# In-projection of two token mixers' chunks taken in pairs: 512-column matmuls for four of five token tiles

## The chip, the cores and the metric

One core of one Trainium2 chip. The metric is the device time of one execution of the kernel, in microseconds (us), as the median of several runs.

## What is computed

One layer of a streaming encoder, for a prompt of 512 tokens and 8 streams of 16 new tokens each: 640 rows, five tiles of 128. The input is normalised and modulated and then multiplied with one wide matrix, and the columns of the product feed three recurrent branches, which a gated merge and a feed-forward part follow.

```python
IN_SPLITS = (SSD_INNER, SSD_CONV_DIM, SSD_HEADS, GLA_HEADS * GLA_DK, GLA_HEADS * GLA_DK,
             GLA_HEADS * GLA_DV, GLA_HEADS * GLA_DV, GLA_RANK, ML_HEADS * ML_DK, ML_HEADS * ML_DK,
             ML_INNER, ML_HEADS, ML_HEADS, ML_INNER, 3 * D_MODEL)
h = _rmsnorm(x, p['g_pre_mix']) * (1.0 + sc1) + sh1          # (640, 1024)
(z, xbc, dt_raw, gq, gk, gv, gr, glr, mq, mk, mv, mi, mf, mo, br) = jnp.split(h @ p['w_in'], idx, axis=-1)
y_a = _group_rmsnorm((ssd(xbc, dt_raw) + xs * d) * silu(z))   # SSD branch
y_b = _group_rmsnorm(gla(gq, gk, gv, glr)) * silu(gr)         # gated linear attention
y_c = _group_rmsnorm(sigmoid(mo + b_o) * mlstm(mq, mk, mv, mi, mf))
merged = sum(sigmoid(br + b)[i] * (y_i @ w_i)); x = x + g1 * _rmsnorm(merged @ w_out)
x = x + g2 * _rmsnorm((silu(h2 @ w_gate) * (h2 @ w_up)) @ w_down)
```

(The last six lines are shortened.) The columns z, gv, gr, mv and mo are 1024 wide each; these are the ones that the change is about.

## The kernel before

**Chunks and units.** The class `Projection` takes the columns of the matrix in chunks of 256 (`CW`). A chunk is 1 MB of weights, all 1024 input channels (8 tiles of 128, index k) by 256 columns. A channel-major chunk (CM: conv, small, gq, mq, br and the merge) puts the weights on the stationary side and 320 rows of activations through, in 4 units. A token-major chunk (TM: z, gv, gr, mv, mo, four of each, and the last projection) has the activations of one token tile as the stationary 128x128 block and the 256 weight columns as the moving operand, in 5 units, one for each token tile. A unit of either kind is 24 matmuls into one PSUM bank: for each of 8 k the three products lo x hi, hi x lo and hi x hi of operands split in two parts (L452 to L454 in a CM unit, L459 to L461 in a TM unit). Units alternate between two banks of `acc`.

**The split.** The raw weights land in one of two buffers (`raw[:, s]`, the slot s alternates by chunk). ACT makes the high part of half a chunk (four k) by a copy with rounding (`split_hi`, L370), and DVE the low part by a subtraction (`split_lo`, L379). Each chunk has two such halves. A chunk has the hi and lo buffers of its slot, so they can be written again only when the last unit of the chunk two places earlier is through. `tabulate` puts the first half in the unit after that, and the second one unit later, or both in the same where the chunk is needed by then. PE waits at a chunk's first unit for both lo halves (`lo_done`).

**Evictions.** A unit of gv or mv is copied from PSUM to `tm_out` by ACT (L503); of z and gr ACT makes the tanh (L505) and DVE multiplies (L562), which gives silu; for mo DVE adds the bias and ACT makes the tanh a unit later. Then ACT's queue stores the 128x256 tile to a buffer in memory (`pm`, L549), from a ring of four places.

**The order.** Each engine walks the same list, `plan`. An entry is a unit of the projection, or a step of a stage: convolution, SSD, GLA, mLSTM, merge. The function `spread` deals a stage's steps evenly over a range of units, and `lead` leaves the units ahead of a stage free for what the stage must load. So between two units of 24 matmuls PE has one to a few short steps of a branch, and ACT and DVE have the same steps between their evictions and splits, in order. In a unit, ACT and DVE do the splits first and the eviction behind them. SSD runs beside z, gq and gv, GLA beside gr, mq and mv, and mLSTM beside mo and br.

Lines of the steps that are named further on: the SSD step is L1387, L158 and L1404 on PE (L1404 waits for L1238 on DVE) and L1313 to L1248 on DVE; SSD's last part is L1482, L1494 and L1502 on PE with L1353 on DVE. GLA opens with L1844 on PE, L1787 on DVE and L1655 and L1657 on ACT, five of each; then come five L1661 on ACT (with the load of another function table ahead) and five L1791 on DVE, and L1879 and L1885 on PE, of which L1885 needs the last of the DVE ones. Then follow levels of L1894 on PE, L1674 on ACT and L1740, L1757 and L1760 on DVE.

## Time and profile before

| | us |
|---|---|
| median of 3 runs (1736.05 to 1737.77) | 1736.09 |
| the profiled execution | 1737.6 |
| its span in the profile | 1735.8 |
| PE busy in the span | 1689.9 (97%) |
| DVE busy | 1015.9 (59%) |
| ACT busy | 644.9 (37%) |

PE's matmuls are pipelined: each is listed with its whole duration, and the next is issued before it ends, so the pitch between two starts is the cost of one, not the duration. In the rows of the timelines the number behind the start is the duration, and a bracket tells for how long the engine stood idle ahead of the row and what ended that.

### The profile page before, as it was taken

The page shows a single profiled execution, that of the slowest core. Times are in us where ns is not written, and L with a number is a line of the kernel's source. Part 1 is how long each engine was busy: PE and PEld are TensorE (multiplying, and loading weights), DVE is VectorE, ACT ScalarE, POOL GpSimd, SP SyncE. Part 2 cuts the span into 40 slices and gives each one's busy share as a digit, 9 for nine tenths or more (in the row PEclk, how much of TensorE's full clock was granted, in tenths as well). Part 3 has the DMA queues.
Part 4 walks back from the last instruction along what each step waited for, and adds up shares of the span by engine and source line. Part 5 has one row for each costly group of instructions (what it writes and reads, how often), then busy time and mean ns, then how long its engine had stood idle before and what let it go on. Part 6 is the DMA issues. An engine that isn't in the chain of part 4 may idle for free.

```text
span 1735.8 us, 30744 instructions
## 1 busy us (share of the span) xinstructions
PE 1689.9 (97%) x12016; PEld 1582.5 (91%) x12016; DVE 1015.9 (59%) x1878; ACT 644.9 (37%) x1336; POOL 85.9 (5%) x160
## 2 busy tenths in 40 slices
PE   5999999999999999999999999999999999999997
PEld 4779998899999998999998899999999999999996
DVE  3745347744656654434443444455667788878886
ACT  4433334433433332233333443322443343343342
POOL 0000000000222220000000000000010000000001
PEclk8999999999999999999999999999999999999999
DMA  9862332575533336744456856445341223233324
GB/s 342 283 236 74 117 112 88 163 226 172 185 130 130 106 126 223 244 150 151 139 162 204 259 176 227 152 155 167 90 134 49 73 74 97 74 97 86 85 74 158
DMA packets 242081, 259.91 MB, mean 150 GB/s; under 512 B 15272, under 2 KB 221032, under 8 KB 239889
## 3 DMA queue, kind: packets, MB, share of 16 engines
q1 hardware_dynamic: 213550, 228.88, 41.5%
q10 hardware_dynamic: 28386, 29.06, 4.9%
q8 instruction: 96, 1.57, 0.4%
q14 instruction: 49, 0.39, 0.1%
HBM read 196.73 MB, written 61.17 MB: 149 GB/s over the span
## 4 chain that ended last, share of the span: by engine, by line
PE 57%; issue 30%; PEld 4%; DVE 3%; ACT 1%; DMA 1%; DVEq 1%; SPq 1%; POOLq 0%; POOL 0%; ACTq 0%; PEldq 0%
PE pj_acc L452 10%; PE pj_acc L454 9%; PE pj_acc L453 9%; PE pj_acc L459 5%; PE pj_acc L460 5%; PE pj_acc L461 5%; PE mx L1894 2%; PEld pj_acc L454 1%; PEld pj_acc L452 1%; PEld pj_acc L453 1%; PE mx L2382 1%; PE mx L2373 1%; PE mx L2428 1%; DMA hd_w<-in_w_ada 1%; PE mx L2653 1%
## 5 line engine op out<-in xcount | busy, mean ns | idle before, releaser
L452 PE MATMUL pj_acc<-pj_act_hi,pj_lo 128*128 128x320 f32 x1176 | 379.6, 323 | 3.2 <-DVE pj_act_lo L808 1.4
L454 PE MATMUL pj_acc<-pj_act_hi,pj_hi 128*128 128x320 f32 x1176 | 364.0, 310 | 0.0
L453 PE MATMUL pj_acc<-pj_act_lo,pj_hi 128*128 128x320 f32 x1176 | 363.8, 309 | 0.0
L459 PE MATMUL pj_acc<-pj_lo,pj_act_hi 128*128 128x256 f32 x880 | 254.7, 289 | 1.2 <-DVE pj_lo L379 0.7
L460 PE MATMUL pj_acc<-pj_hi,pj_act_lo 128*128 128x256 f32 x880 | 248.8, 283 | 0.0
L461 PE MATMUL pj_acc<-pj_hi,pj_act_hi 128*128 128x256 f32 x880 | 248.8, 283 | 0.0
L452 PEld LDWEIGHTS pj_acc<-pj_act_hi,pj_lo 128*128 128x128 f32 x1176 | 221.6, 188 | 25.1 <-issue 21.6
L453 PEld LDWEIGHTS pj_acc<-pj_act_lo,pj_hi 128*128 128x128 f32 x1176 | 221.7, 189 | 3.8 <-issue 3.4
L454 PEld LDWEIGHTS pj_acc<-pj_act_hi,pj_hi 128*128 128x128 f32 x1176 | 221.4, 188 | 0.0
L379 DVE TENSOR_TENSOR pj_lo<-pj_raw,pj_hi 128x1024 fp32r<-128x1024 f32 (+1 forms) x136 | 165.5, 1221 | 73.5 <-ACT pj_hi L370 69.8
L459 PEld LDWEIGHTS pj_acc<-pj_lo,pj_act_hi 128*128 128x128 f32 x880 | 168.4, 191 | 11.6 <-issue 10.4
L460 PEld LDWEIGHTS pj_acc<-pj_hi,pj_act_lo 128*128 128x128 f32 x880 | 168.5, 191 | 0.6 <-issue 0.5
L461 PEld LDWEIGHTS pj_acc<-pj_hi,pj_act_hi 128*128 128x128 f32 x880 | 168.4, 191 | 0.0
L370 ACT ACTIVATE pj_hi<-pj_raw 128x1024 fp32r<-128x1024 f32 (+1 forms) x136 | 141.7, 1052 | 40.1 <-PE pj_acc L454 30.4
L406 ACT ACTIVATE pj_hi<-pj_raw 128x512 fp32r<-128x512 f32 (+1 forms) x136 | 92.1, 698 | 152.2 <-PE mx L3084 81.2
L413 DVE TENSOR_TENSOR pj_lo<-pj_raw,pj_hi 128x512 fp32r<-128x512 f32 (+1 forms) x136 | 103.6, 774 | 17.5 <-ACT pj_hi L406 13.3
L3017 PE MATMUL mx<-ff_t_hi,pj_lo 128*128 128x320 f32 x304 | 94.0, 309 | 0.3 <-issue 0.3
L3019 PE MATMUL mx<-ff_t_hi,pj_hi 128*128 128x320 f32 x304 | 93.9, 309 | 0.0
L3018 PE MATMUL mx<-ff_t_lo,pj_hi 128*128 128x320 f32 x304 | 93.9, 309 | 0.0
L452 PE MATMUL pj_acc<-mg_yt_hi,pj_lo 128*128 128x320 f32 x256 | 79.6, 311 | 1.0 <-DVE mg_yt_lo L2683 1.0
L453 PE MATMUL pj_acc<-mg_yt_lo,pj_hi 128*128 128x320 f32 x256 | 79.0, 309 | 0.0
L454 PE MATMUL pj_acc<-mg_yt_hi,pj_hi 128*128 128x320 f32 x256 | 79.0, 309 | 0.0
(431 smaller groups left out, 3126.2 us busy)
## 6 DMA issues: line engine op xcount, KB each, us to landing
pj_raw<-in_w_in SPq DMA_DIRECT2D x50, 1024.0 KB, 5.6
ar_w<-in_w_ada SPq DMA_DIRECT2D x16, 1024.0 KB, 7.2
pm<-pj_tm_out ACTq DMA_DIRECT2D x100, 128.0 KB, 2.8
pj_raw<-in_w_ffn_gate SPq DMA_DIRECT2D x22, 512.0 KB, 4.0
pj_raw<-in_w_ffn_up SPq DMA_DIRECT2D x22, 512.0 KB, 5.4
pj_raw<-in_w_ffn_down SPq DMA_DIRECT2D x11, 1024.0 KB, 5.0
hd_w<-in_w_ada SPq DMA_DIRECT2D x16, 512.0 KB, 11.7
pt<-pj_cm_out ACTq DMA_DIRECT2D x48, 160.0 KB, 2.2
```

The source lines that it names most:

```text
L370: self.nc.scalar.activation(hi[:, k, 0:w], raw[:, k, 0:w], ACT.Copy).then_inc(self.hi_done, 1)
L379: self.nc.vector.tensor_tensor(lo[:, k, 0:w], raw[:, k, 0:w], hi[:, k, 0:w].bitcast(F32), ALU.subtract).then_inc(self.lo_done, 1)
L413: self.nc.vector.tensor_tensor(self.block(self.lo, n, q), self.block_source(n, q), self.block(self.hi, n, q).bitcast(F32), ALU.subtract).t ...
L452: nc.tensor.matmul(out, lo[:, k, col], ahi[:, k, tok], start=(k == 0), stop=False)
L453: nc.tensor.matmul(out, hi[:, k, col], alo[:, k, tok], start=False, stop=False)
L454: last = nc.tensor.matmul(out, hi[:, k, col], ahi[:, k, tok], start=False, stop=(k == KT - 1))
L459: nc.tensor.matmul(out, ahi[:, k, tok], lo[:, k], start=(k == 0), stop=False)
L460: nc.tensor.matmul(out, alo[:, k, tok], hi[:, k], start=False, stop=False)
L461: last = nc.tensor.matmul(out, ahi[:, k, tok], hi[:, k], start=False, stop=(k == KT - 1))
L3017: nc.tensor.matmul(out, wlo[:, k], ahi[:, k], start=(k == 0), stop=False)
L3018: nc.tensor.matmul(out, whi[:, k], alo[:, k], start=False, stop=False)
L3019: last = nc.tensor.matmul(out, whi[:, k], ahi[:, k], start=False, stop=(k == 3))
```

## The change

Two neighbouring chunks of z, gv, gr, mv or mo make a pair: the first (in slot 1) is the one with the higher columns, and the second, its `mate` (slot 0), the one with the lower. Token tile 0 is multiplied for each alone, as before. For tiles 1 to 4 there is one wide unit for both: 24 matmuls whose moving operand is the 256 columns of slot 0 and the 256 of slot 1, so 512 columns into one bank. The units of a pair are, in order: tile 0 of the first chunk, the four wide units, tile 0 of the mate. What took 10 units takes 6. The matmuls on these columns go from 100 units of 24 with 256 columns to 20 of 24 with 256 and 40 of 24 with 512.

- A wide unit counts as two entries of the plan, the first four k and ("rest") the last four, so the stages' steps stand at half units too; ACT and DVE evict at the second.
- The split of a chunk follows from `tabulate` as before, whose rule gives both halves in one unit: those of the next pair's first chunk stand in the unit of the mate's tile 0, those of the next mate in the unit after it.
- PE waits for a token-major chunk's lo halves one by one, the second only ahead of its fifth k (`weights_in`); a wide unit waits for the mate's.
- Wide units are evicted as 128x512 and stored as 256 KB; the ring has three places of 512 columns in place of four of 256.

The order on DVE at the first gv chunk. In it L1262 to L1248 are the end of an SSD step (L1310 to L1296 after) and L379 (L396 after) is the lo half of the second gv chunk, or the mate. Before:

```order
L1262 TENSOR_TENSOR ss_state<-ss_state,ss_sm 128x512
L1265 TENSOR_TENSOR ss_state<-ss_state,mx 128x512 [waits mx_shared57]
L1245 TENSOR_TENSOR ss_y<-ss_y,ss_xd 128x512
L1248 TENSOR_TENSOR ss_y<-ss_y,ss_z 128x512 [waits mx_shared59]
L379 TENSOR_TENSOR pj_lo<-pj_raw,pj_hi 128x1024 [waits pj_hi_done]
L1231 TENSOR_TENSOR ss_w<-ss_w,mx 128x512 [waits mx_shared50,mx_shared28]
L1256 TENSOR_TENSOR ss_y<-mx,ss_sm 128x512 [waits mx_shared54]
L1272 TENSOR_SCALAR ss_y<-ss_y,ss_sq 128x512 [waits mx_shared60]
L1272 TENSOR_SCALAR ss_y<-ss_y,ss_sq 128x512
L379 TENSOR_TENSOR pj_lo<-pj_raw,pj_hi 128x1024 [waits pj_hi_done]
```

After:

```order
L1310 TENSOR_TENSOR ss_state<-ss_state,ss_sm 128x512
L1313 TENSOR_TENSOR ss_state<-ss_state,mx 128x512 [waits mx_shared57]
L1293 TENSOR_TENSOR ss_y<-ss_y,ss_xd 128x512
L1296 TENSOR_TENSOR ss_y<-ss_y,ss_z 128x512 [waits mx_shared59]
L396 TENSOR_TENSOR pj_lo<-pj_raw,pj_hi 128x1024 [waits pj_hi_done] x2
L1279 TENSOR_TENSOR ss_w<-ss_w,mx 128x512 [waits mx_shared50,mx_shared28]
L1304 TENSOR_TENSOR ss_y<-mx,ss_sm 128x512 [waits mx_shared54]
L1320 TENSOR_SCALAR ss_y<-ss_y,ss_sq 128x512 [waits mx_shared60]
L1320 TENSOR_SCALAR ss_y<-ss_y,ss_sq 128x512
```

Both lo halves stand now behind the same SSD step, where the second stood behind the next one.

The order on ACT between the second and third gr chunk, where GLA opens. L505 (L548 after) is the tanh of the eviction, L1655 and L1657 (L1703 and L1705) and L1661 (L1709) are GLA's, and L370 (L387) is the hi half of the next chunk. Before:

```order
L505 ACTIVATE pj_tm_out<-pj_acc 128x256 [waits pj_tm_stored3,pj_acc_full]
L1655 ACTIVATE gl_s_in<-gl_la 128x512 [waits mx_opening0]
L1657 ACTIVATE gl_s_in<-gl_s_in 128x512
L549 DMA pm<-pj_tm_out 128x256 [waits pj_read0]
L505 ACTIVATE pj_tm_out<-pj_acc 128x256 [waits pj_tm_stored0,pj_acc_full]
L1661 ACT_TABLE_LOAD
L1661 ACTIVATE gl_s_in<-gl_s_in 128x512 x5
L549 DMA pm<-pj_tm_out 128x256 [waits pj_read1]
L505 ACT_TABLE_LOAD [waits pj_tm_stored1]
L505 ACTIVATE pj_tm_out<-pj_acc 128x256 [waits pj_acc_full]
L370 ACTIVATE pj_hi<-pj_raw 128x1024 [waits pj_acc_full,pj_loaded0]
```

After:

```order
L548 ACTIVATE pj_tm_out<-pj_acc 128x512 [waits pj_tm_stored1,pj_acc_full]
L1703 ACTIVATE gl_s_in<-gl_la 128x512 [waits mx_opening0]
L1705 ACTIVATE gl_s_in<-gl_s_in 128x512
L387 ACTIVATE pj_hi<-pj_raw 128x1024 [waits pj_acc_full,pj_loaded1]
L387 ACTIVATE pj_hi<-pj_raw 128x1024
L593 DMA pm<-pj_tm_out 128x512 [waits pj_read1]
L548 ACTIVATE pj_tm_out<-pj_acc 128x256 [waits pj_tm_stored2,pj_acc_full]
L1709 ACT_TABLE_LOAD
L1709 ACTIVATE gl_s_in<-gl_s_in 128x512 x5
L387 ACTIVATE pj_hi<-pj_raw 128x1024 [waits pj_acc_full,pj_loaded0]
L387 ACTIVATE pj_hi<-pj_raw 128x1024
```

The hi halves of the next pair's first chunk stand now between the last L1705 and the table load, and those of its mate right behind the five L1709, ahead of the next eviction.

The core of the diff (the ring and the evictions, `slots` in the calls for the stages behind GLA, and the loops of the engines change in the same manner):

```diff
@@ -242,19 +242,35 @@
         self.hi = m.sb("hi", [P, 2, KT, CW], F32R)
         self.lo = m.sb("lo", [P, 2, KT, CW], F32R)
         self.acc = m.ps("acc", [P, 2, 512])
-        self.tm_out = m.sb("tm_out", [P, self.RING, CW])
+        self.tm_out = m.sb("tm_out", [P, self.WIDE_RING, 2 * CW])
         self.cm_out = m.sb("cm_out", [P, self.RING, HALF])
         self.hi_done, self.lo_done, self.acc_full = E("hi_done"), E("lo_done"), E("acc_full")
         self.loaded = [E("loaded%d" % s) for s in range(4)]
         self.read = [E("read%d" % b) for b in range(2)]
         self.opening_read = E("opening_read")
         self.tanh_done, self.biased = E("tanh_done"), E("biased")
-        self.tm_stored = [E("tm_stored%d" % r) for r in range(self.RING)]
+        self.tm_stored = [E("tm_stored%d" % r) for r in range(self.WIDE_RING)]
         self.cm_stored = [E("cm_stored%d" % r) for r in range(self.RING)]
         self.tabulate()
 
     def how(self, u):
         return self.chunks[self.units[u][0]].how
+
+    def wide(self, u):
+
+        n, x = self.units[u]
+        return self.chunks[n].mate is not None and x > 0
+
+    def part(self, stage, u):
+        return (1 if stage else 0) if self.wide(u) else None
+
+    def span(self, u):
+
+        c = self.chunks[self.units[u][0]]
+        return (self.chunks[c.mate].dst, 2 * CW) if self.wide(u) else (c.dst, CW)
+
+    def tm_slot(self, u):
+        return self.tm_out[:, self.ring[u] % self.WIDE_RING, 0:self.span(u)[1]]
 
     def tabulate(self):
 
@@ -264,8 +280,9 @@
         seen, tm, cm, used = {}, 0, 0, [0] * 8
         for u, (n, x) in enumerate(self.units):
             how = self.chunks[n].how
-            self.first[n] = u if self.first[n] is None else self.first[n]
-            self.final[n] = u
+            for own in (n, self.chunks[n].mate) if self.wide(u) else (n,):
+                self.first[own] = u if self.first[own] is None else self.first[own]
+                self.final[own] = u
             self.nth.append(seen.get(how, 0))
             seen[how] = self.nth[-1] + 1
             self.ring.append(cm if how in self.CM else tm if how in self.TM else None)
@@ -420,16 +437,24 @@
     def unit_out(self, n, x):
         return self.out(self.first[n] + x)[:, 0:HALF]
 
-    def multiply(self, pe, u):
+    def weights_in(self, pe, u, k):
+
+        n = self.units[u][0]
+        own = self.chunks[n].mate if self.wide(u) else n
+        if u == self.first[own] and k % 4 == 0:
+            pe.wait_ge(self.lo_done, self.index[own, k // 4] + 1)
+
+    def multiply(self, pe, u, part=None):
+
         nc = self.nc
         n, x = self.units[u]
         c = self.chunks[n]
         hi, lo = self.buffers(n)[1:] if c.how not in ("wino", "down") else (None, None)
         if c.how == "wino":
             pe.wait_ge(self.lo_done, self.index[n, x] + 1)
-        elif u == self.first[n]:
+        elif u == self.first[n] and c.how not in self.TM:
             pe.wait_ge(self.lo_done, self.index[n, self.last_job[n]] + 1)
-        if self.rank[u]:
+        if self.rank[u] and part != 1:
             pe.wait_ge(self.read[self.bank[u]], self.rank[u])
         if c.how == "down":
             return self.ffn.multiply(pe, c.dst, n, x, self.out(u), self.acc_full)
@@ -452,6 +477,20 @@
                 nc.tensor.matmul(out, lo[:, k, col], ahi[:, k, tok], start=(k == 0), stop=False)
                 nc.tensor.matmul(out, hi[:, k, col], alo[:, k, tok], start=False, stop=False)
                 last = nc.tensor.matmul(out, hi[:, k, col], ahi[:, k, tok], start=False, stop=(k == KT - 1))
+        elif c.how in self.TM:
+            tok = slice(x * P, (x + 1) * P)
+            out = self.out(u)[:, 0:self.span(u)[1]]
+            if self.wide(u):
+                assert (self.slot[c.mate], self.slot[n]) == (0, 1)
+                hi, lo = (w[:].rearrange("p s k c -> p k s c") for w in (self.hi, self.lo))
+                out = out.rearrange("p (s c) -> p s c", s=2)
+            for k in range(KT) if part is None else range(4 * part, 4 * part + 4):
+                self.weights_in(pe, u, k)
+                nc.tensor.matmul(out, ahi[:, k, tok], lo[:, k], start=(k == 0), stop=False)
+                nc.tensor.matmul(out, alo[:, k, tok], hi[:, k], start=False, stop=False)
+                last = nc.tensor.matmul(out, ahi[:, k, tok], hi[:, k], start=False, stop=(k == KT - 1))
+            if part == 0:
+                return
         else:
             tok = slice(x * P, (x + 1) * P)
             out = self.out(u)[:, 0:CW]
@@ -546,28 +589,33 @@
             self.evicted(act, u)
             if c.how == "bias_tm":
                 act.wait_ge(self.biased, self.nth[u] + 1)
-            act.dma_start(self.pm[x * P:(x + 1) * P, c.dst:c.dst + CW], self.tm_out[:, r % self.RING, :]
-                          ).then_inc(self.tm_stored[r % self.RING], 16)
-
-    def dve_unit(self, dve, u):
+            dst, width = self.span(u)
+            act.dma_start(self.pm[x * P:(x + 1) * P, dst:dst + width], self.tm_slot(u)
+                          ).then_inc(self.tm_stored[r % self.WIDE_RING], 16)
+
+    def dve_unit(self, dve, u, part=None):
         nc = self.nc
         n, x = self.units[u]
         c = self.chunks[n]
-        for k, q in self.splits[u]:
-            self.split_lo(dve, k, q)
+        if part != 1:
+            for k, q in self.splits[u]:
+                self.split_lo(dve, k, q)
+        if part == 0:
+            return
         acc, read = self.out(u), self.opening_read if u in self.OPENING else self.read[self.bank[u]]
         if c.how == "silu_tm":
-            out = self.tm_out[:, self.ring[u] % self.RING, :]
+            out = self.tm_slot(u)
             dve.wait_ge(self.tanh_done, self.nth[u] + 1)
-            nc.vector.scalar_tensor_tensor(out, out, 1.0, acc[:, 0:CW], ALU.add, ALU.mult).then_inc(read, 1)
+            nc.vector.scalar_tensor_tensor(out, out, 1.0, acc[:, 0:self.span(u)[1]], ALU.add, ALU.mult).then_inc(read, 1)
         elif c.how == "bias_tm":
-            out = self.tm_out[:, self.ring[u] % self.RING, :]
+            out = self.tm_slot(u)
             dve.wait_ge(self.acc_full, u + 1)
             self.ring_free(dve, u)
             if self.nth[u] == 0:
                 dve.wait_ge(self.mo_bias_in, 16)
-            at = c.dst - S_MO
-            nc.vector.tensor_tensor(out, acc[:, 0:CW], self.mo_bias[:, at:at + CW], ALU.add).then_inc(read, 1)
+            dst, width = self.span(u)
+            at = dst - S_MO
+            nc.vector.tensor_tensor(out, acc[:, 0:width], self.mo_bias[:, at:at + width], ALU.add).then_inc(read, 1)
         elif c.how == "merge":
             self.dve_late(dve, u - 1)
             dve.wait_ge(self.acc_full, u + 1)
@@ -3315,25 +3363,29 @@
             plan.append((ada, ada.STEPS[u - 3]))
     n_conv = sum(s is conv for s, _ in plan)
     rest = conv.STEPS[n_conv:]
-    for k, s in enumerate(rest):
-        plan += [(None, u_z + k), (conv, s)]
+
+    def slots(start, stop):
+        return [(part, u) for u in range(start, stop) for part in ((None, "rest") if proj.wide(u) else (None,))]
+
+    opened = slots(u_z, u_qk + 2)
+    for s in rest:
+        plan += [opened.pop(0), (conv, s)]
     plan.append((small, small.STEPS[0]))
-    u_ssd = u_z + len(rest)
     split = ssd.STEPS.index(("b", 0, 0)) + 1
-    spread(plan, ssd, ssd.STEPS[:split], range(u_ssd, u_qk + 2))
-    spread(plan, ssd, ssd.STEPS[split:], range(u_qk + 2, u_gr - 1))
-    lead(plan, gla, range(u_gr - 1, u_gr + 4))
-    spread(plan, gla, gla.STEPS, range(u_gr + 4, u_mo - 1))
+    spread(plan, ssd, ssd.STEPS[:split], opened)
+    spread(plan, ssd, ssd.STEPS[split:], slots(u_qk + 2, u_gr - 1))
+    lead(plan, gla, slots(u_gr - 1, u_gr + 3))
+    spread(plan, gla, gla.STEPS, slots(u_gr + 3, u_mo - 1))
     split = mlstm.STEPS.index(("head", 0, 3)) + 1
-    lead(plan, mlstm, range(u_mo - 1, u_mo + 4))
-    spread(plan, mlstm, mlstm.STEPS[:split], range(u_mo + 4, u_br + 2))
-    spread(plan, mlstm, mlstm.STEPS[split:], range(u_br + 2, u_merge - 12), "wts")
-    lead(plan, merge, range(u_merge - 12, u_merge - 8))
-    spread(plan, merge, merge.STEPS[:NT], range(u_merge - 8, u_merge))
-    spread(plan, merge, merge.STEPS[NT:2 * NT], range(u_merge, u_merge + 14))
-    spread(plan, merge, [], range(u_merge + 14, u_merge + 16))
-    spread(plan, merge, merge.STEPS[2 * NT:], range(u_merge + 16, u_merge + 30))
-    spread(plan, merge, [], range(u_merge + 30, u_out))
+    lead(plan, mlstm, slots(u_mo - 1, u_mo + 3))
+    spread(plan, mlstm, mlstm.STEPS[:split], slots(u_mo + 3, u_br + 2))
+    spread(plan, mlstm, mlstm.STEPS[split:], slots(u_br + 2, u_merge - 12), "wts")
+    lead(plan, merge, slots(u_merge - 12, u_merge - 8))
+    spread(plan, merge, merge.STEPS[:NT], slots(u_merge - 8, u_merge))
+    spread(plan, merge, merge.STEPS[NT:2 * NT], slots(u_merge, u_merge + 14))
+    spread(plan, merge, [], slots(u_merge + 14, u_merge + 16))
+    spread(plan, merge, merge.STEPS[2 * NT:], slots(u_merge + 16, u_merge + 30))
+    spread(plan, merge, [], slots(u_merge + 30, u_out))
     for u in range(u_out, len(proj.units)):
         plan.append((None, u))
         v = u - u_out - 3
@@ -3464,7 +3516,11 @@
                                        ("TM", "copy_tm", C_GV, S_GV, 4), ("TM", "silu_tm", C_GR, S_GR, 4),
                                        ("CM", "copy_cm", C_MQ, R_MQ, 8), ("TM", "copy_tm", C_MV, S_MV, 4),
                                        ("TM", "bias_tm", C_MO, S_MO, 4), ("CM", "gate_cm", C_BR, 0, 12)):
-        chunks += [Chunk(kind, how, [(0, CW, cols(w, col + n * CW))], dst + n * CW) for n in range(count)]
+        for n in range(count):
+            at = (n + 1 - 2 * (n % 2) if kind == "TM" else n) * CW
+            chunks.append(Chunk(kind, how, [(0, CW, cols(w, col + at))], dst + at,
+                                mate=len(chunks) + 1 if kind == "TM" and n % 2 == 0 else None,
+                                units=1 if kind == "TM" and n % 2 else None))
     for name in ("w_br_ssd", "w_br_gla", "w_br_ml"):
         chunks += [Chunk("CM", "merge", [(0, CW, cols(a[name][0], n * CW))], n * CW) for n in range(4)]
     chunks += [Chunk("TM", "out", [(0, CW, cols(a["w_out"][0], n * CW))], n * CW) for n in range(4)]
```

## Rows read from the trace of the kernel before

**Rows 1.** The page: busy us, share of the span and instructions of each engine
```profile
PE 1689.9 (97%) x12016; PEld 1582.5 (91%) x12016; DVE 1015.9 (59%) x1878; ACT 644.9 (37%) x1336; POOL 85.9 (5%) x160
```

**Rows 2.** The page: groups by line: busy us, mean ns | idle before, releaser
```profile
L459 PE MATMUL pj_acc<-pj_lo,pj_act_hi 128*128 128x256 f32 x880 | 254.7, 289 | 1.2 <-DVE pj_lo L379 0.7
L370 ACT ACTIVATE pj_hi<-pj_raw 128x1024 fp32r<-128x1024 f32 (+1 forms) x136 | 141.7, 1052 | 40.1 <-PE pj_acc L454 30.4
```

**Rows 3.** Timeline of ACT, second z chunk: start us, us, engine, line
```profile
173.18 0.38 ACT L505 ACTIVATE pj_tm_out<-pj_acc 128x256 f32<-128x256 f32 x1 [3.28 <-PE pj_acc L461]
...
178.94 0.38 ACT L505 ACTIVATE pj_tm_out<-pj_acc 128x256 f32<-128x256 f32 x1 [2.50 <-PE pj_acc L461]
```

**Rows 4.** Timeline of PE in the feed-forward part, the first and the last of 29 matmuls
```profile
1340.62 0.39 PE L3082 MATMUL mx<-pj_lo,ff_f 128*128 128x512 f32 x1
...
1346.97 0.39 PE L3083 MATMUL pj_acc<-pj_hi,ff_f 128*128 128x512 f32 x1
```

**Rows 5.** Groups of ACT and DVE by form: busy us, mean ns | idle before
```profile
L1215 ACT ACTIVATE ss_s_t<-mx 128x512 f32<-128x512 f32 x16 | 8.3, 605 | 0.2
...
L562 DVE SCALAR_TENSOR_TENSOR pj_tm_out<-pj_tm_out,pj_acc 128x256 f32<-128x256 f32 x40 | 16.8, 420 | 50.7 <-ACT pj_tm_out L505 50.7
L2294 DVE SCALAR_TENSOR_TENSOR ml_c_b<-ml_c_b,ml_dc_all,mx 128x512 f32<-128x512 f32 x24 | 16.3, 743 | 23.6 <-PE mx L2441 23.6
```

**Rows 6.** The page: DMA issues: count, KB each, median us to landing
```profile
pj_raw<-in_w_in SPq DMA_DIRECT2D x50, 1024.0 KB, 5.6
...
pm<-pj_tm_out ACTq DMA_DIRECT2D x100, 128.0 KB, 2.8
```

**Rows 7.** Timelines of PE and of DVE where the z chunks begin
```profile
165.95 0.37 PE L459 MATMUL pj_acc<-pj_lo,pj_act_hi 128*128 128x256 f32 x1
...
169.43 0.47 PE L2576 MATMUL mx<-table,pj_small_cm 40*128 40x40 f32 x5 [0.26 <-DVE pj_tm_out L562]
...
167.70 1.23 DVE L379 TENSOR_TENSOR pj_lo<-pj_raw,pj_hi 128x1024 fp32r<-128x1024 f32 x1
```

**Rows 8.** Timelines of PE and of DVE where the gv chunks begin
```profile
324.54 0.68 PE L459 MATMUL pj_acc<-pj_lo,pj_act_hi 128*128 128x256 f32 x1
...
334.70 1.08 PE L1404 MATMUL mx<-ss_xdt,ss_w 128*128 128x64 f32 x8 [1.20 <-DVE ss_xd L1238]
...
325.54 1.22 DVE L379 TENSOR_TENSOR pj_lo<-pj_raw,pj_hi 128x1024 fp32r<-128x1024 f32 x1
```

**Rows 9.** Timelines of PE and of DVE between the second and third gv chunk
```profile
361.00 1.17 PE L1494 MATMUL mx<-ss_b_b,ss_xt 32*128 32x128 f32 x32
...
367.74 0.36 PE L459 MATMUL pj_acc<-pj_lo,pj_act_hi 128*128 128x256 f32 x1
...
362.24 4.85 DVE L1353 SCALAR_TENSOR_TENSOR kp_x_tm<-kp_x_tm,ss_dec_col,mx 128x128 f32<-128x128 f32 x16 [9.70 <-PE mx L1494]
```

**Rows 10.** Timelines of PE, ACT and DVE where GLA opens, gr chunks
```profile
434.64 1.12 PE L1844 MATMUL mx<-gl_gw,pj_small_cm 16*128 16x512 f32 x2
435.69 0.39 PE L459 MATMUL pj_acc<-pj_lo,pj_act_hi 128*128 128x256 f32 x1
...
438.05 0.63 ACT L1657 ACTIVATE gl_s_in<-gl_s_in 128x512 f32<-128x512 f32 x1
...
439.32 1.28 ACT L1661 ACT_TABLE_LOAD   x1
...
441.27 3.10 DVE L1791 SCALAR_TENSOR_TENSOR gl_la<-gl_la,gl_s_in 128x512 f32<-128x512 f32 x5 [1.57 <-ACT gl_s_in L1661]
```

**Rows 11.** Timelines of PE and of DVE in a later gr chunk
```profile
466.15 1.05 PE L1894 MATMUL mx<-gl_xf 128*128 128x128 f32 x8
...
469.91 1.05 PE L1894 MATMUL mx<-gl_xf 128*128 128x128 f32 x8
...
467.28 0.76 DVE L1740 TENSOR_TENSOR gl_xf<-gl_ex,gl_qk 128x256 f32<-128x256 f32 x2
...
468.95 0.93 DVE L1760 TENSOR_TENSOR gl_att<-gl_att,gl_tmp 128x512 f32<-128x512 f32 x1
```

86 lines of the change are left out of this document (45 added, 41 removed).

## The prediction

> **What bounds the kernel now.** I read the page first: TensorE (PE) is busy 97% of the span, DVE 59%, ACT 37% [rows 1]. So the time is PE's pitch from one matmul to the next, plus the few places where PE waits; work of DVE and ACT costs only where PE has to wait for it. Second, the grouped instructions for what the change touches: the token-major matmuls and the two halves of the split (hi by ACT, 1.05 us a half chunk [rows 2], then lo by DVE, 1.23 us [rows 7]). Third, the timeline of the three engines at each place where a pair begins, because there the change shortens the time between "this buffer is free" and "its new weights are needed". At the 256-column matmuls the kernel before waits for a lo half once, 0.7 us in the whole span [rows 2]: the splits are hidden almost entirely. The profiled execution took 1737.6 us (span 1735.8, the other 1.8 lie around it), 1.5 above the median of the runs; the sum below is made on the profiled span, is a difference, and is applied to the median, 1736.09.
>
> **What it saves.** A matmul of 256 columns is issued every 0.120 us: evictions of neighbouring units with no step between them stand 2.88 us apart, for 24 matmuls [rows 3]. A matmul of 512 columns of the same type is in the feed-forward part: 28 intervals from 1340.62 to 1346.97 are 6.35 us, 0.2268 each [rows 4]. The two widths give 13 ns fixed and 0.417 ns a column. A wide unit takes 24 x 0.2268 = 5.44 us where two narrow ones took 5.76: 0.32 saved. There are 10 pairs with 4 wide units each: 40 x 0.317 = **-12.7 us**. The new matmul reads its 512 columns as two pieces of 256 from the two weight buffers; no row shows such an operand. I take the price of the contiguous one (the conversion of type, the size and the stationary tile are the same); the other bound is the price of two narrow ones, no gain at all.
>
> The Trainium skill (TensorE: Matmul & The Clock Gate, "Back-to-back issue gap") gives an isolated warm matmul N/2.4 plus about 2.5 ns, and a sustained 131 ns at N=512. By the first, 960 merged matmuls would save 2.4 us instead of 12.7, and the sum would end at 1747.5. The rows speak against both figures: 120 ns at 256 columns is 13 above 256/2.4, and 512 columns take 227 ns, not 131.
>
> **Evictions and stores** cost nothing. A wide eviction is 0.61 us on ACT and 0.74 on DVE [rows 5] in place of twice 0.38 [rows 3] and 0.42, so both engines are relieved; PE has two banks and comes back to one after 2.88 us at the earliest. The stores go from 100 of 128 KB, landing in 2.8 us [rows 6], to 40 of 256 and 20 of 128 KB. With three ring places the place of a unit is written again three units later, 11 us or more; even a doubled landing is covered. The 1 MB loads need 5.6 us to landing [rows 6] and are issued, as before, when the raw buffer is split; from there to the next split of that buffer is a pair less two units, four wide ones or 21 us.
>
> **What it costs: the split of a pair.** Before, the buffer of a chunk was free five units (14.4 us) before it was needed. Now the first chunk of the next pair may be split only when the last wide unit is through, and PE needs it after one narrow unit, 2.88 us later; the second chunk is split in the unit after that and needed again 2.88 us later. Eviction 0.61, hi half 1.05, lo half 1.23 and about 0.2 of start are 3.1 us. So PE waits a little at each quiet boundary, and more where a stage's step stands ahead of the split on DVE or ACT. One at a time:
> - z, first pair. DVE is in a block of the convolution until 167.5 and makes the lo half from 167.70 to 168.9; PE is ready for the first wide unit at 165.95. 2.9, less the wait of 0.26 at 169.43 that goes [rows 7]: **2.7**.
> - gv, first pair. DVE makes the half from 325.54 to 326.76 behind nine operations of the SSD step, PE wants it at 324.54 [rows 8]: **2.2**.
> - gv, pair to pair. The 16 operations at 362.24 end at 367.1, the lo half then at 368.4; PE, one step, one narrow unit and one step on, is there at 367.74 [rows 9]: **0.65**.
> - gr, pair to pair, where GLA opens. From PE's step at 434.64 the last log pair on ACT ended at 438.68, 4.04 later. The wide eviction makes that 4.6 (0.22 on ACT, 0.32 on DVE more); hi and lo follow, 6.9. PE is there after 1.05 + 2.88 = 3.93: 2.95. Then the table load of 1.28 and five operations of ACT, with 3.10 of DVE right behind, are ready at 12.0, while PE, which has two narrow units as cover where it had three, wants them at 10.6: 1.4. Then the mate's half at 13.4 against 12.8: 0.6. Together [rows 10] **4.95**.
> - gr to mq. The channel-major chunk still waits for both halves. After the last wide unit come 0.2 of start, the two evictions (0.61 and 0.74) and the GLA operations that take 2.6 from 467.28 to the end of the one at 468.95, then two lo halves, 2.4: 6.5. PE is there at 4.55, 3.76 from one of its steps to the next (466.15 to 469.91) and 0.8 for the second step [rows 11]: **1.95**.
> - Quiet boundaries: z pair to pair, gv to gr, mv to mo, mo pair to pair, 0.25 each: **1.0**. z to gq, mv's two and mo to br have a step on PE that covers, 0.
> - In the SSD chains PE already waits for DVE (1.20 at 334.70 [rows 8]). The chain does not get shorter when the unit beside it does: **0.4** of the gain is not seen.
>
> Sum: 2.7 + 2.2 + 0.65 + 4.95 + 1.95 + 1.0 + 0.4 = 13.85. Against 12.7 that is +1.1: 1736.09 + 1.1 = **1737.2**. The change gives as much as it takes.
>
> Each boundary term has bounds: at least 0 where the stage's steps come earlier than today (they are spread over the same number of slots, and a slot is now 2.72 us instead of 2.88), at most one lo half (1.23) more than put down. The two entries are sure, as PE's and DVE's rows stand there today with nothing of the change ahead of them.
>
> **Rivals.**
> 1. *Only the entries cost.* The boundaries inside (terms three to six, 8.55 us) hide: a wait of PE at one is time that DVE and ACT catch up, and steps drift ahead of PE after the first. For it: before, such halves ended far ahead of their use. Against: the hi half cannot start before PE is through with the buffer, whatever the queues do. 1736.1 - 12.7 + 4.9 + 0.4 = 1728.7, faster.
> 2. *The second half is late too.* PE asks for it 12 matmuls (1.44 us) after the first, and it comes 1.14 to 1.23 after the first: the margin is 0.2 to 0.3. One stage operation of 0.69 on DVE, or one eviction of 0.38 on ACT, that gets between or ahead costs that margin, and the next half is then late as well. From that point five of the seven boundaries between pairs cost a lo half more: 5 x 1.23 = 6.2, 1743.3, slower. For it: the queues are in order and both engines are in step with PE there. Against: the two halves stand one behind the other in both orders.
> 3. *The wide matmul is no wide matmul.* The operand in two pieces is issued at the pitch of two narrow ones; the gain is 0, all waits stay: 1736.1 + 13.8 = 1749.9. For it: no row shows the form. Against: 13 ns of fixed time is a cost of each instruction, and half as many are issued.
>
> **How the numbers follow.** The forecast has 0.46, with a range of its own from 1733 to 1741 (each boundary term by half). Rival 1 has 0.24, rival 2 0.22, rival 3 with the rule of the 2.5 ns 0.08. A difference of 0.2%, 3.5 us, is about what a measurement of this kernel can tell from no change: the bounds are 1732.6 and 1739.6. Faster: rival 1 and the lower edge of the forecast, 0.27. Slower: rivals 2 and 3 and the upper edge, 0.35. The same: 0.38. The range for 8 in 10 goes from 1728 to 1744; it takes in the forecast, two thirds of rival 1 and nearly all of rival 2.
>
> **What the profile after would show.** The 512-column token-major matmuls 0.227 us apart (at 0.240 rival 3 holds). PE's waits for the lo halves, today 0.7 us at these matmuls, at about 12 us, of which the entries of z and gv have 2.9 and 2.2 and the opening of GLA some 4: if only the entries stand there, rival 1; if waits stand in the middle of the first narrow or wide unit of a pair, rival 2. PE's wait for the chain that starts with the table load, 1.4. The evictions must not appear among PE's releasers, nor the stores among those of ACT or DVE. I am wrong if PE's waits for the lo halves are under 6 or over 18 us, or if the time moves at a place that has no token-major unit.

## The result, and the profile after

| | before | changed |
|---|---|---|
| median of 8 runs, us | 1736.15 | 1741.21 |
| lowest and highest | 1735.63, 1737.77 | 1739.75, 1742.45 |
| profiled execution (span) | 1737.6 (1735.8) | 1741.4 (1739.6) |

The ratio is 1.0025, with a 95% interval of 1.0016 to 1.0033: slower by 2.8 to 5.7 us. The median lies just beyond the 0.2% that a measurement of this kernel can tell, the lower end of the interval just inside. On another chip, with both kernels measured anew, the ratio was 1.0021 (1.0012 to 1.0030). Forecast were +1.1 us and "the same"; the range, 1728 to 1744, holds the time.

First the page of the changed kernel: busy us, share and instructions of each engine, and the groups by line that answer to [rows 1] and [rows 2].

```profile
PE 1685.0 (97%) x11056; PEld 1532.4 (88%) x11056; DVE 1011.2 (58%) x1854; ACT 638.5 (37%) x1296; POOL 86.4 (5%) x160
...
L477 PE MATMUL pj_acc<-pj_act_hi,pj_lo 128*128 128x320 f32 x1176 | 379.0, 322 | 4.5 <-DVE pj_lo L396 2.3
...
L489 PE MATMUL pj_acc<-pj_lo,pj_act_hi 128*128 128x512 f32 (+1 forms) x480 | 177.3, 369 | 8.1 <-DVE pj_lo L396 7.4
```

The 960 matmuls fewer are there (12016 before). PE's waits for a lo half at the five paired groups of columns went from none to 7.4 us (the 0.7 of before is at the last projection, and is still there under another line). At channel-major chunks they went from 1.0 to 2.3 us; the new 1.3 stand where mq begins. That is 8.7 us more, where the prediction had about 12 and called itself wrong under 6 or over 18. PE's waits in the trace, us in total, times, longest:

```profile
PE pj_acc L489 <- DVE pj_lo L396: 7.4, 5, 2.9
...
PE mx L1452 <- DVE ss_xd L1286: 2.9, 3, 1.3
...
PE mx L1933 <- DVE gl_la L1839: 1.0, 1, 1.0
...
PE mx L1530 <- DMA kp_x_tm<-in_state_ssd: 0.5, 1, 0.5
```

Cutting PE's timeline at the first matmul of each family of chunks tells where the time went. The parts, in us (worked out from the starts in the timelines; the last column is the difference):

| part | before | changed | |
|---|---|---|---|
| from 110 us to z | 52.87 | 52.18 | -0.7 |
| z | 61.75 | 64.33 | +2.6 |
| gq | 93.48 | 93.50 | 0 |
| gv, gr | 161.84 | 165.73 | +3.9 |
| mq | 158.39 | 161.09 | +2.7 |
| mv, mo | 144.22 | 140.44 | -3.8 |
| br to the end | 953.15 | 952.32 | -0.8 |

The first line differs by about as much between executions of one kernel. The +2.7 of mq is no loss at mq: 24 of GLA's matmuls, 2.6 us, stand beside mq now and stood beside gr before. So gv and gr lost 3.9 + 2.6, and the parts are to be added up: from z on +4.6. With the saving of 12.7, PE lost 17.3 somewhere. The 0.8 less from br to the end was not forecast; 0.3 of it is a shorter wait of mLSTM, and the rest was not traced. One step of the loss shows in the timeline of PE where the z chunks begin (start, duration; compare [rows 7] and, for the pitch, [rows 4]):

```profile
165.15 0.27 PE L1076 MATMUL mx<-table,cv_tail 128*27 128x128 f32 x1
168.28 0.47 PE L489 MATMUL pj_acc<-pj_lo,pj_act_hi 128*128 128x512 f32 x1 [2.87 <-DVE pj_lo L396]
168.59 0.44 PE L490 MATMUL pj_acc<-pj_hi,pj_act_lo 128*128 128x512 f32 x1
168.83 0.63 PE L491 MATMUL pj_acc<-pj_hi,pj_act_hi 128*128 128x512 f32 x1
169.26 0.63 PE L489 MATMUL pj_acc<-pj_lo,pj_act_hi 128*128 128x512 f32 x1
...
171.82 0.58 PE L489 MATMUL pj_acc<-pj_lo,pj_act_hi 128*128 128x512 f32 x1
172.23 0.39 PE L490 MATMUL pj_acc<-pj_hi,pj_act_lo 128*128 128x512 f32 x1
172.46 0.39 PE L491 MATMUL pj_acc<-pj_hi,pj_act_hi 128*128 128x512 f32 x1
```

The wait of 2.87 was forecast at 2.9; PE comes to the wide matmul 3.1 us after the point where the kernel before issued it. What was not forecast stands behind it: eight matmuls 0.427 us apart (168.83 to 171.82 are seven intervals in 2.99 us) where 0.227 is the pitch, and at 172.23 it is 0.23 again. That is half speed, and the granted clock says so. Stretches of the changed kernel: us, PE busy, PEclk, DMA share, GB/s:

```profile
160.00:165.00 5.00, 5.00 (x42) 1.00 0.00 0
165.00:170.00 5.00, 2.13 (x9) 0.88 0.00 0
170.00:175.00 5.00, 4.63 (x19) 0.78 0.79 238
325.00:330.00 5.00, 2.90 (x11) 0.92 0.09 33
330.00:335.00 5.00, 5.00 (x25) 0.74 0.47 146
```

There are two stretches of 3.4 us at the lower level, 1.2 GHz, one behind the wait at z and one behind the wait at gv; in the kernel before the granted clock is 1.00 from 60 to 1700 us. In each, eight matmuls come 0.20 us later than they should: 1.6 us. The wait at gv (timeline of PE, for [rows 8]):

```profile
325.83 1.10 PE L1509 MATMUL mx<-ss_xt,kp_b_tm 128*128 128x512 f32 x2 [0.29 <-DVE ss_state L1313]
328.72 0.47 PE L489 MATMUL pj_acc<-pj_lo,pj_act_hi 128*128 128x512 f32 x1 [1.80 <-DVE pj_lo L396]
```

The idle time is 1.80, and the delay against the order without the wait 2.4, as the two matmuls ahead take 0.53 from their start to the next one's.

### The profile page after: what moved, and what is told of

Read it like the earlier page. It is cut to its first block, busy times and chain, and to the rows that moved or that the text cites. A ratio compares the mean times of both kernels' runs of the same rounds, so it can differ in the third digit from the quotient of the medians.

```text
span 1739.6 us, 28667 instructions
## 1 busy us (share of the span) xinstructions
PE 1685.0 (97%) x11056; PEld 1532.4 (88%) x11056; DVE 1011.2 (58%) x1854; ACT 638.5 (37%) x1296; POOL 86.4 (5%) x160
## 4 chain that ended last, share of the span: by engine, by line
PE 55%; issue 30%; DVE 4%; PEld 3%; DMA 3%; ACT 2%; SPq 1%; DVEq 1%; POOLq 0%; POOL 0%; ACTq 0%; PEldq 0%
PE pj_acc L477 10%; PE pj_acc L479 9%; PE pj_acc L478 9%; PE pj_acc L489 5%; PE pj_acc L491 5%; PE pj_acc L490 5%; PE mx L1942 2%; PEld pj_acc L479 1%; PEld pj_acc L477 1%; PEld pj_acc L478 1%; DMA pj_raw<-in_w_in 1%; PE mx L2430 1%; DMA hd_w<-in_w_ada 1%; PE mx L2421 1%; PE mx L2476 1%
## 5 line engine op out<-in xcount | busy, mean ns | idle before, releaser
L396 DVE TENSOR_TENSOR pj_lo<-pj_raw,pj_hi 128x1024 fp32r<-128x1024 f32 (+1 forms) x136 | 164.1, 1222 | 61.5 <-ACT pj_hi L387 58.5
L489 PE MATMUL pj_acc<-pj_lo,pj_act_hi 128*128 128x512 f32 (+1 forms) x480 | 177.3, 369 | 8.1 <-DVE pj_lo L396 7.4
L491 PE MATMUL pj_acc<-pj_hi,pj_act_hi 128*128 128x512 f32 (+1 forms) x480 | 171.8, 358 | 0.0
L490 PE MATMUL pj_acc<-pj_hi,pj_act_lo 128*128 128x512 f32 (+1 forms) x480 | 171.0, 356 | 0.0
L387 ACT ACTIVATE pj_hi<-pj_raw 128x1024 fp32r<-128x1024 f32 (+1 forms) x136 | 139.6, 1051 | 39.8 <-PE pj_acc L479 30.4
L489 PEld LDWEIGHTS pj_acc<-pj_lo,pj_act_hi 128*128 128x128 f32 x480 | 91.5, 191 | 32.2 <-issue 20.6
L491 PEld LDWEIGHTS pj_acc<-pj_hi,pj_act_hi 128*128 128x128 f32 x480 | 91.2, 190 | 13.5
L490 PEld LDWEIGHTS pj_acc<-pj_hi,pj_act_lo 128*128 128x128 f32 x480 | 91.7, 191 | 12.3 <-issue 0.2
```

Source lines behind the costliest of these rows:

```text
L387: self.nc.scalar.activation(hi[:, k, 0:w], raw[:, k, 0:w], ACT.Copy).then_inc(self.hi_done, 1)
L396: self.nc.vector.tensor_tensor(lo[:, k, 0:w], raw[:, k, 0:w], hi[:, k, 0:w].bitcast(F32), ALU.subtract).then_inc(self.lo_done, 1)
L489: nc.tensor.matmul(out, ahi[:, k, tok], lo[:, k], start=(k == 0), stop=False)
L490: nc.tensor.matmul(out, alo[:, k, tok], hi[:, k], start=False, stop=False)
L491: last = nc.tensor.matmul(out, ahi[:, k, tok], hi[:, k], start=False, stop=(k == KT - 1))
```

## The experiments

The theory from this comparison: the changed kernel wins 12.7 by pitch, loses some 14 by waits, as forecast, and up to 3.4 (half of the two stretches) by the clock behind the two longest of them. The rivals: the slow matmuls come from something else (fresh weight buffers, the loads); the loss comes from the order of the steps; the saving does not come through. The differences are a few us, so that beside the ratios the parts of each trace are compared, as in the table above; most of these repeat to 0.1 us where the clock is the same, and all to 0.3 but where a wait for a load from memory (L1530, 0.4 to 1.9 us) differs. The cuts of code leave out the lines around them.

### The waits filled with matmuls

```diff
+        if u == self.first[own] and k == 0 and self.wide(u) and self.nth[u] == 1 and self.how(u) in ("silu_tm", "copy_tm"):
+            for _ in range(13 if self.how(u) == "silu_tm" else 9):
+                self.nc.tensor.matmul(self.out(u), self.acts(self.chunks[n])[0][:, 0, 0:P],
+                                      self.acts(self.chunks[n])[0][:, 1, 0:512], start=True, stop=True)
         if u == self.first[own] and k % 4 == 0:
             pe.wait_ge(self.lo_done, self.index[own, k // 4] + 1)
```

> The changed kernel, with 13 matmuls of 512 columns more ahead of PE's wait at the first wide unit of z and 9 more at that of gv; their product is overwritten, and nothing of the computation is left out. They fill the two waits, which end when DVE is ready in either case. Theory: the changed kernel loses to TensorE's clock, not only to the waits: in its trace the granted clock is 0.5 for 3.4 us right behind each of the two long waits (matmuls of 512 columns 0.427 us apart instead of 0.227), which costs 1.7 us each. With the waits filled the clock stays at 1.00, the waits for the lo halves at these two places go to about 0, the place is left no later, and the time falls by 3.4 us, to about 1737.8. Rival: the slow matmuls are how the first reads of freshly written weight buffers run, or contention with the loads behind them; then the time stays at 1741.2 or rises by what the added matmuls overshoot (under 0.5).

Timeline of PE with the first wait filled:

```profile
164.64 3.25 PE L446 MATMUL pj_acc<-pj_act_hi 128*128 128x512 f32 x13
167.73 0.44 PE L493 MATMUL pj_acc<-pj_lo,pj_act_hi 128*128 128x512 f32 x1
168.00 0.40 PE L494 MATMUL pj_acc<-pj_hi,pj_act_lo 128*128 128x512 f32 x1
168.24 0.39 PE L495 MATMUL pj_acc<-pj_hi,pj_act_hi 128*128 128x512 f32 x1
```

Stretches of the same kernel (us, PE busy, PEclk, DMA share, GB/s):

```profile
165.00:170.00 5.00, 5.00 (x23) 1.00 0.03 4
170.00:175.00 5.00, 4.63 (x24) 1.00 0.74 243
```

The clock stays at 1.00, and the wide matmuls run at 0.23 to 0.24 from the second on. The z part is 62.69 instead of 64.33, that of gv and gr 164.45 instead of 165.73 (with 0.3 us more of a wait for a load in it): 2.9 us of the expected 3.4 came back in these parts. The whole is less clear, 1740.17 (1738.44 to 1741.08), ratio 1.0017 (1.0008 to 1.0026) against 1.0025 and 1.0021 of the changed kernel: 0.7 to 1.4 us by the ratios, and the intervals overlap. The same buffers were read and the same loads ran behind, at full pitch, so fresh buffers and loads are out as the cause. The place of the loss is shown by the parts; its size in the median is not.

### The entries taken apart

```diff
+            alone = NT if dst in (S_Z, S_GV) and n < 2 else 1
-                                mate=len(chunks) + 1 if kind == "TM" and n % 2 == 0 else None,
-                                units=1 if kind == "TM" and n % 2 else None))
+                                mate=len(chunks) + 1 if kind == "TM" and n % 2 == 0 and alone < NT else None,
+                                units=alone if kind == "TM" and n % 2 else None))
```

Here `alone` is the number of units that a chunk of the pair has for itself: all five (`NT`) for the first two chunks of z and of gv.

> The changed kernel with the first two chunks of z and of gv not paired (tile by tile, each chunk alone, as before the change); the other eight pairs as changed. Theory: the two entries cost 3.1 (z) and 2.4 (gv) of wait and 3.4 of clock and give 8 x 0.317 = 2.5 of pitch, so that without them the time is 6.4 lower, 1734.8, 1.3 under the kernel before. Rival, the moved order of the steps or the later boundaries carry the loss: only the 2.5 of pitch is lost, or the waits come back at the next boundary, 1741 to 1744.

1734.02, ratio 0.9981 (0.9972 to 0.9990), so faster than the kernel before by 3.3 us (1.3 expected) and 6.2 below the run with the filled waits, on the same chip. The z part is 60.62, 3.7 under the changed kernel (3.1 of wait and 1.6 of clock less, against the 1.3 that four wide units had saved); that of gv and gr 162.10, 3.6 less, in which the wait of 0.60 at the next gv pair is gone too. The parts behind are unchanged (mq 161.08), so nothing came back later. Two pairs of ten turn the change from a gain into a loss. The other eight still wait (1.56, 0.99 and 1.30 us from GLA's opening to mq), but save more than that.

### Two narrow tiles in a pair

```diff
-        return self.chunks[n].mate is not None and x > 0
+        return self.chunks[n].mate is not None and x >= self.chunks[n].narrow
...
+            alone = 2
-                                units=1 if kind == "TM" and n % 2 else None))
+                                units=alone if kind == "TM" and n % 2 else None))
```

`narrow` is set to `alone`. The mate has two units of its own, too.

> The changed kernel with two narrow tiles of each chunk in a pair instead of one: tiles 0 and 1 of the first chunk, three wide units, tiles 0 and 1 of the mate. The next pair's first chunk and the mate then each have 5.76 us between the last use of their buffer and the first need, and the saving is 30 x 0.317 = 9.5 instead of 12.7. Theory: cover is what is short; the waits of about 13 us and the 3.4 of clock fall to under 1.5 us together, and the time is about 1736.1 - 9.5 + 1.0 = 1727.6, range 1726 to 1730, faster than both kernels. Rival, the steps' order or the wide evictions hold PE up: 3.2 of saving is lost and the waits stay, 1744.

1734.61, ratio 0.9987 (0.9978 to 0.9995): faster, but by about 2.2 us where 8.5 were expected, and outside the range put down (1726 to 1730). Behind 60 us no stretch of low clock is left before the last 12, and the entries wait no more. One wait had grown (timeline of PE, where GLA opens):

```profile
443.15 0.39 PE L489 MATMUL pj_acc<-pj_lo,pj_act_hi 128*128 128x256 f32 x1 [2.44 <-DVE pj_lo L396]
```

It is in the middle of a unit (and the clock did not fall behind it). The timelines of ACT and DVE of the same run show its cause:

```profile
436.89 1.28 ACT L1709 ACT_TABLE_LOAD   x1
...
439.76 1.13 ACT L1709 ACTIVATE gl_s_in<-gl_s_in 128x512 f32<-128x512 f32 x2
440.80 1.04 ACT L387 ACTIVATE pj_hi<-pj_raw 128x1024 fp32r<-128x1024 f32 x1
...
441.88 1.23 DVE L396 TENSOR_TENSOR pj_lo<-pj_raw,pj_hi 128x1024 fp32r<-128x1024 f32 x1
```

With two narrow units, the rule of `tabulate` puts the second half one unit later, and there it stands behind GLA's table load and its five operations. Another wait, for a state that a DMA loads (L1530), was 1.4 us, where it was 0.5 in the changed kernel and none before. From z on the trace is 3.2 us shorter than that of the kernel before, so 6.3 of the 9.5 saved were lost; the two waits are 3.9 of them, and the rest was not traced.

### Both halves together, and a mixed version

```diff
-                both = self.first[n] <= back + 1
+                both = self.first[n] <= back + 1 or c.how in self.TM and self.chunks[std[-2]].how in self.TM
```

In the mixed version `alone` is 1 for mv and mo, and 2 for the others.

> Two narrow tiles of each chunk in a pair, and both halves of the next pair's split in the first of the two units behind the last wide one. In the trace of the run with two narrow tiles the second lo half stood behind GLA's table load and its five operations on ACT (hi half at 440.80, lo half to 443.1), and PE waited 2.44 us for it in the middle of the first narrow unit of the last gr pair. Theory: with both halves ahead of the table load that wait is gone and nothing else comes: 2.4 under the run with two narrow tiles, 4.5 under the kernel before (ratio 0.9974). Rival: PE then reaches L1933 before GLA's DVE operations are ready, which the two hi halves make 1 us later, and waits there instead: 1.0 to 1.5 of the 2.4 comes back.

> As the run with both halves together, with two narrow tiles for the pairs of z, gv and gr and one for those of mv and mo. From mv to mo the changed kernel had 140.44 us against 140.91 with two narrow tiles: the four more wide units (1.27 us) bring 0.5 there. Theory: 0.5 less than the run with two narrow tiles everywhere, ratio 0.9971. Rival: no difference that can be measured, since the boundaries with one narrow tile cost what the wide units bring.

Both halves together: 1731.4, ratio 0.9970 (0.9958 to 0.9981). The wait is gone, and the first narrow unit goes through (timeline of PE):

```profile
440.37 0.38 PE L489 MATMUL pj_acc<-pj_lo,pj_act_hi 128*128 128x256 f32 x1
443.33 1.05 PE L1927 MATMUL mx<-gl_qk 128*128 128x128 f32 x8
444.22 1.06 PE L1933 MATMUL mx<-table,gl_la 128*128 128x128 f32 x8
```

L1933 follows L1927 after 0.89 us, as it should, so the rival's wait did not come. Another did, where the second z pair begins: ACT makes both hi halves ahead of an eviction, and PE waits 0.57 us for that eviction's second step on DVE.

```profile
192.75 0.39 PE L489 MATMUL pj_acc<-pj_lo,pj_act_hi 128*128 128x256 f32 x1 [0.57 <-DVE pj_tm_out L609]
```

So the part of gv and gr is 2.0 shorter than with two narrow tiles alone, and that of z 0.6 longer. The mixed version: 1730.2, ratio 0.9964 (0.9950 to 0.9978). That is 0.5 to 1 us below, and the intervals overlap; the part of mv and mo, the only one that the edit changes, is 140.55 against 140.46, so its four more wide units brought nothing, and the rival was right on this; the 1.1 us between the two traces lie in the part of gv and gr, where the wait for the state's load was 0.4 us instead of 1.5. Both beat the kernel before by 5 to 6.5 us.

### The wide units in two narrow runs

```diff
-            for k in range(KT) if part is None else range(4 * part, 4 * part + 4):
-                self.weights_in(pe, u, k)
+            if self.wide(u):
+                out, hi, lo = out[:, part], hi[:, :, part], lo[:, :, part]
+            for k in range(KT):
+                if part != 1:
+                    self.weights_in(pe, u, k)
```

> The changed kernel, where each wide unit is made by two runs of 24 matmuls of 256 columns, the mate's columns first, into the same bank; order, waits, splits, evictions and stores as changed. The mate's second lo half is then needed 1.44 us after the first instead of 2.72. Theory: only the pitch differs; 960 matmuls of 0.2268 become 1920 of 0.120, 12.7 us more, 1753.9. Rival, that a matmul with the operand in two pieces is no cheaper than two narrow ones, is excluded by the trace; what is open is whether the saving comes through to the end: if the waits took up part of it (PE waiting for chains of DVE and ACT that last the same), it is 9 to 12.

1751.94, ratio 1.0080 (1.0066 to 1.0094). Against the changed kernel the parts are longer by 2.2 (z, 8 wide units, 2.5 expected), 5.1 (gv and gr, 16 units, 5.1 expected) and 4.0 (mv and mo, 5.1 expected), 11.3 in all. The 5.1 has luck in it, as PE waits longer for the state's load here (0.47 us in the changed kernel):

```profile
399.06 1.20 PE L1533 MATMUL mx<-table,kp_x_tm 128*128 128x128 f32 x9 [1.91 <-DMA kp_x_tm<-in_state_ssd]
```

Without those 1.4 us it is 9.9 of 12.7, and the ratios of the two kernels give 9.5 to 10.2. So the pitch is worth about 10 us in the end, as the rival had it (9 to 12); that a wide matmul costs as much as two narrow ones (rival 3 of the prediction) is out. In its profile the clock fell at both entries, with narrow matmuls behind the waits.

### The waits alone, in the kernel before

```diff
         elif u == self.first[n]:
             pe.wait_ge(self.lo_done, self.index[n, self.last_job[n]] + 1)
+        elif u in (self.first[self.first_of("silu_tm")] + 1, self.first[self.first_of("copy_tm")] + 1):
+            pe.wait_ge(self.lo_done, self.index[n + 1, 0] + 1)
```

> The kernel before, with one edit: at the second unit of the first z chunk and of the first gv chunk PE waits for the first lo half of the chunk that follows, as the changed kernel must there; every matmul stays narrow. Theory: the wait alone lowers the clock. PE waits 2.9 us (z, of which 0.26 comes back at the next step) and 2.2 (gv), and behind each the granted clock is 0.5 for about 3.4 us, 1.6 us each: 8.0 us in all, ratio 1.0046, and the z part of the trace is 4.2 longer than 61.75. Rival: it takes the wide matmuls to bring the clock down; then only the waits cost, 4.8 us, ratio 1.0028.

1742.47, ratio 1.0036 (1.0023 to 1.0049), between the two expectations (1.0046 and 1.0028). The profiled execution had the wait of 2.78 us at z and one of 1.71 at gv, and full clock behind both. The z part is 64.79, 3.0 over the kernel before, and that of gv and gr 163.82, 2.0 over it: waits only. So for this execution the rival was right, and the theory in its first form (a wait of that length brings the clock down) had fallen. The spread of its times, 1741.4 to 1745.2, left another form: it comes in some executions. Two more executions of the same kernel were profiled for that. (The first text below puts the median 1.4 to 5 us above the profiled execution, and the wait at gv at 1.9; they are 0.7 and 1.71.)

> The narrow kernel with the two waits, once more in profile. In its first profile the waits of 2.78 us (z) and 1.9 (gv) were followed by full clock, but its median was 1.4 to 5 us above the time of that execution. Theory: the fall of the clock behind such a wait comes in some executions and not in others, whatever the width of the matmuls; one of the looks at this kernel should show it, with the z part at about 66.4 instead of 64.79, or the gv part 1.6 longer. Rival: it needs what the changed order adds, and never comes here.

> The same kernel, a third look. As for the second: the theory expects the granted clock at 0.5 for some us behind one of the two waits in one of the looks, the rival in none.

The second execution has it at both places, the third at neither. The second, timeline of PE:

```profile
168.78 0.39 PE L461 MATMUL pj_acc<-pj_lo,pj_act_hi 128*128 128x256 f32 x1 [2.79 <-DVE pj_lo L379]
...
170.07 0.28 PE L462 MATMUL pj_acc<-pj_hi,pj_act_lo 128*128 128x256 f32 x1
...
170.94 0.41 PE L461 MATMUL pj_acc<-pj_lo,pj_act_hi 128*128 128x256 f32 x1
171.15 0.41 PE L462 MATMUL pj_acc<-pj_hi,pj_act_lo 128*128 128x256 f32 x1
```

And its stretches (us, PE busy, PEclk, DMA share, GB/s):

```profile
165.00:170.00 5.00, 2.21 (x19) 1.00 0.00 0
170.00:175.00 5.00, 4.63 (x29) 0.66 0.67 213
```

The parts are 66.13 and 165.16, 1.3 longer each than in the other two (64.80 and 163.81). The same kernel, the same wait to 0.01 us (2.78 and 2.79), and once half speed behind it and twice not; and it takes no wide matmul. The fall did not come with the wait's end: PE ran matmuls at full pitch for 1.5 us behind it, and the clock fell at 170.3.

### The changed kernel and the filled waits once more

Further profiled executions, two of the changed kernel and one of the one with the filled waits, with no edit.

> The changed kernel as it is, beside the kernel before on this chip, for the comparison with the run whose waits were filled (ratio 1.0017) on another: all theories expect a ratio of 1.0025 to 1.003, and two stretches of 3.4 us at granted clock 0.5 behind the waits of z and gv.

> The kernel whose two waits are filled with matmuls, a second look. Both theories: granted clock 1.00 from 100 us on to the end of the projection, z part 62.7.

> The changed kernel, a third look. If the fall of the clock is a matter of the execution, it may be missing at one of the two places this time (z part 62.6 instead of 64.3, the part of gv and gr 164.0 instead of 165.7); if the changed order brings it always, both are there as in the first two.

The first of the two of the changed kernel (median 1740.11, ratio 1.0021, 1.0012 to 1.0030) has the two stretches again. There the clock fell 0.5 us before the wait at z ended; over all the traces the fall lies between that and 1.5 us behind a wait's end. The other has one, behind the wait at z; its part of gv and gr is 164.33 instead of 165.75, with 0.1 us more of the wait for the state's load in it, so the fall costs 1.5. Stretches of this one:

```profile
165.00:170.00 5.00, 2.22 (x7) 0.88 0.03 3
170.00:175.00 5.00, 4.60 (x19) 0.78 0.79 243
325.00:330.00 5.00, 2.91 (x11) 1.00 0.09 33
330.00:335.00 5.00, 5.00 (x32) 1.00 0.56 171
```

The kernel with the filled waits had no fall this time either (z part 62.68). Taken together, the clock fell at 5 of 6 such waits in the changed kernel, at both in the one with split wide units, at 2 of 6 in the narrow kernel with the waits, and at none of the 4 places where matmuls fill them. What decides it in one execution is open; the length of the wait and the width of the matmuls don't. The two places of one execution may not be independent, so these are three, one, three and two executions: whether the changed order makes the fall more likely than the narrow one is open too. That not every execution of the changed kernel pays for both falls is part of why the median of the filled version gained less than its parts; whether it is all of it was not shown.

## Why the prediction was right or wrong

**The saving: right in the pitch.** 0.317 us a wide unit, 12.7 in all, by pitch; the run with split wide units shows some 10 of it at the end of the kernel.

**The waits: the sum was right, its terms were not all.** From z on PE lost 17.3 us, of which 3.2 are clock, so 14.1 for everything else; put down were 13.85. Some of this agreement is luck. Measured is how much later PE comes to its next matmul, which is a little more than the idle time in the brackets:

| term | forecast | measured |
|---|---|---|
| z, first pair | 2.7 | 3.1 (idle 2.87), and the 0.26 at the next step stayed |
| gv, first pair | 2.2 | 2.4 (idle 1.80) |
| gv, pair to pair | 0.65 | 0.85 (idle 0.60) |
| GLA opening, gr | 4.95 (2.95 + 1.4 + 0.6) | 1.7 + 1.2 + 0.3 = 3.2 (idle 1.56, 0.99, 0.09) |
| gr to mq | 1.95 | 1.55 (idle 1.30) |
| quiet boundaries | 1.0 | 1.7, of which mo pair to pair 0.8 |
| SSD chains | 0.4 | 0.2 |
| load of a state, L1530 | none | 0.6 (idle 0.47) |

The measured terms add up to 13.6. Another 1.3 us is in small steps that these rows don't name one by one, and the 0.8 less from br on brings the whole to 14.1.

The two entries were read off the rows of before [rows 7, 8] and came out within 0.4. The opening of GLA was put down at half as much again as it cost. The step of the sum that failed took 4.04 us from PE's step to the end of the last log pair out of [rows 10] and added the longer evictions. In the changed trace the same distance is 3.38 (PE's L1892 at 441.99, ACT's L1705 ends at 445.37): ACT's eviction had been late there before, behind another pair of operations, and with the eviction only at the end of a wide unit it no longer was. Of the 0.54 us added for the wider evictions little counted: ACT's is over at 442.7 and DVE's at 443.4, 0.3 after PE's step has ended. Two hi halves in a row take 1.99, not 2.1. A distance between two engines was treated as a latency, where part of it was a queue that the change cleared. Timelines of PE, ACT and DVE of the changed kernel, for [rows 10]:

```profile
447.73 0.35 PE L489 MATMUL pj_acc<-pj_lo,pj_act_hi 128*128 128x256 f32 x1 [1.56 <-DVE pj_lo L396]
...
442.09 0.60 ACT L548 ACTIVATE pj_tm_out<-pj_acc 128x512 f32<-128x512 f32 x1 [0.53 <-PE pj_acc L491]
...
444.74 0.63 ACT L1705 ACTIVATE gl_s_in<-gl_s_in 128x512 f32<-128x512 f32 x1
...
445.28 1.99 ACT L387 ACTIVATE pj_hi<-pj_raw 128x1024 fp32r<-128x1024 f32 x2
...
446.36 2.36 DVE L396 TENSOR_TENSOR pj_lo<-pj_raw,pj_hi 128x1024 fp32r<-128x1024 f32 x2 [2.35 <-ACT pj_hi L387]
```

**The clock: missing.** The sum took each wait at its own length. The two longest, the ones that were most certain, brought 1.6 us each on top. From z on the changed trace is 4.6 longer: 1.4 for saving and waits, where the forecast was 1.1, and 3.2 for the clock. Less the 0.8 that the start differs by, these are the 3.8 between the profiled executions. Without the clock's part the change would lie inside the 0.2%. The sign of the forecast (a little slower) held, its class ("the same") did not quite. The Trainium skill (TensorE: Matmul & The Clock Gate, "HAM oscillation — how this bites in real kernels") warns of the clock that falls when PE idles inside a kernel; the prediction weighed that page's pitch and not this. The traces agree that it happens, though not each time: granted clock 0.5 at waits of 1.7 to 2.9 us.

**The rivals.** The first (only the entries cost) was wrong for the changed kernel; the boundaries inside did cost (8.6 us put down, some 7.3 measured). The second (a second half late as well) did not decide here, but its mechanism is the wait of 2.44 us of the run with two narrow tiles. The third is excluded. The rule of the 2.5 ns is excluded by the same run: it would have had the split units cost 2.4, and they cost about 10.

## What to carry to other kernels

A larger tile that joins two buffers joins their life spans, too: the refill that had five units of cover has one. Here two tiles left narrow at each handoff, a quarter of the saving, turned +0.25% into -0.3%, once both halves of the split stood ahead of the stage's block. Price a wait of PE by its length and by what the clock may do behind it; and before adding to a distance between two engines, see how much of it is a queue.
